# Expert stage of a transformer block: plain float32 weights streamed past stationary tokens, in place of stationary weights cut in two parts

**Profiler page.** How to read it: one execution, slowest core, us unless ns; L and a number is a source line. 1 busy time by engine, 2 the same in 40 slices (tenths; PEclk the granted TensorE clock), 3 DMA queues, 4 the chain that set the end, 5 groups by cost and what they waited for, 6 DMA issues and landing times.

```text
span 2248.4 us, 40140 instructions
## 1 busy us (share of the span) xinstructions
PE 1885.2 (84%) x15654; PEld 1678.8 (75%) x15654; DVE 1582.2 (70%) x1750; ACT 1306.8 (58%) x1752; POOL 866.6 (39%) x594
## 2 busy tenths in 40 slices
PE   5998789996990489889889898898988989889885
PEld 4797667765540389789789797887978979889784
DVE  4149968886639688678677776776866768667672
ACT  4136667775221267567576675765756657567572
POOL 1056610000210365364472553725527346264370
PEclk7999989997895699999998898998989989899897
DMA  5112564411441499899898898988989889889793
GB/s 173 29 41 89 133 154 86 81 54 38 161 168 60 132 305 329 275 289 313 267 332 256 274 310 254 327 263 274 311 254 300 287 263 322 256 273 310 243 291 89
DMA packets 442755, 487.07 MB, mean 217 GB/s; under 512 B 12368, under 2 KB 424656, under 8 KB 442496
## 3 DMA queue, kind: packets, MB, share of 16 engines
q1 hardware_dynamic: 433600, 456.35, 63.3%
q0 software_dynamic: 9088, 29.83, 6.1%
HBM read 456.31 MB, written 34.01 MB: 218 GB/s over the span
## 4 chain that ended last, share of the span: by engine, by line
PE 60%; POOL 14%; DVE 10%; ACT 7%; issue 7%; DMA 1%; POOLq 0%; DVEq 0%; ACTq 0%; SPq 0%
PE PS L1563 14%; PE PS L1584 12%; PE PS L1566 7%; PE PS L1587 6%; POOL a_hl L619 5%; PE PS L1372 3%; PE PS L1505 3%; POOL act_f L616 3%; ACT w_hi L873 3%; PE PS L1348 2%; PE PS L1333 2%; POOL sums L596 2%; PE PS L1424 2%; POOL a_bf L617 2%; PE PS L1404 2%
## 5 line engine op out<-in xcount | busy, mean ns | idle before, releaser
L1212 DVE TENSOR_TENSOR w_lo<-raw,w_hi 128x2048 bf16<-128x2048 f32 x384 | 893.1, 2326 | 149.2 <-ACT w_hi L873 141.6
L873 ACT ACTIVATE w_hi<-raw 128x2048 fp32r<-128x2048 f32 x384 | 732.1, 1907 | 2.4 <-issue 2.4
L1563 PE MATMUL PS<-x_hl,w_hi 128*128 128x260 f32 x4096 | 617.2, 293 | 2.0 <-DVE x_bf L1254 1.3
L1563 PEld LDWEIGHTS PS<-x_hl,w_hi 128*128 128x128 f32 x4096 | 521.2, 189 | 7.1 <-DVE gu L1225 3.0
L1584 PE MATMUL PS<-a_hl,w_hi 128*128 128x260 f32 x2048 | 330.2, 320 | 114.8 <-POOL a_hl L619 106.4
L1584 PEld LDWEIGHTS PS<-a_hl,w_hi 128*128 128x128 f32 x2048 | 299.1, 220 | 118.4 <-issue 117.0
L1566 PE MATMUL PS<-x_bf,w_lo 128*128 128x130 bf16 x4096 | 328.7, 222 | 0.0
L616 POOL TENSOR_TENSOR act_f<-silu,gu 128x260 f32<-128x260 f32 x112 | 141.3, 1262 | 389.3 <-ACT silu L890 389.3
L619 POOL TENSOR_TENSOR a_hl<-act_f,a_hl 128x260 fp32r<-128x260 f32 x112 | 268.7, 2399 | 14.2 <-ACT a_hl L897 12.0
L1566 PEld LDWEIGHTS PS<-x_bf,w_lo 128*128 128x128 bf16 x4096 | 238.5, 98 | 26.0
L901 ACT ACTIVATE ypart<-PS 128x130 f32<-128x130 f32 x128 | 35.7, 279 | 266.2 <-PE PS L1587 266.2
(11 more groups left out here) (169 smaller groups left out, 2665.0 us busy)
## 6 DMA issues: line engine op xcount, KB each, us to landing
raw<-in_w_gate SPq DMA_DIRECT2D x128, 1024.0 KB, 5.7
raw<-in_w_up SPq DMA_DIRECT2D x128, 1024.0 KB, 8.2
raw<-in_w_down SPq DMA_DIRECT2D x128, 1024.0 KB, 7.4
stk<-parts POOLq DMA_DIRECT2D x24, 520.0 KB, 9.3
w_raw<-in_w_in SPq DMA_DIRECT2D x12, 512.0 KB, 4.4
parts<-stage SPq DMA_DIRECT2D x16, 346.0 KB, 2.9
w_out_r<-in_w_out SPq DMA_DIRECT2D x2, 2048.0 KB, 17.7
sums<-out_half SPq DMA_DIRECT2D x16, 256.0 KB, 2.0
```

The source lines that it names most:

```text
L873: act.activation(w_hi[c % CUT][:, 2048 * h:2048 * h + 2048], raw[c % RAW][:, 2048 * h:2048 * h + 2048], ACT.Copy).then_inc(hi_ready, 1)
L1212: dve.tensor_tensor(w_lo[c % CUT][:, cols], raw[c % RAW][:, cols], w_hi[c % CUT][:, cols].bitcast(F32), ALU.subtract).then_inc(lo_ready, 1)
L1563: pe.matmul(PS[:, bank, 0:2 * CAP], hi[:, k, f * P:(f + 1) * P], x_hl[:, k, :], start=k == 0, stop=False, skip_group_check=True)
```

**Timings so far.**

| | before |
|---|---|
| time, median of 3 | 2255.55 us |
| profiled execution, its span | 2248.4 us |
| PE busy | 1885.2 us, 84% |
| PE weight load busy | 1678.8 us, 75% |
| DVE busy | 1582.2 us, 70% |
| ACT busy | 1306.8 us, 58% |
| POOL busy | 866.6 us, 39% |
| DMA | 487.07 MB, mean 217 GB/s |
| cut on ACT, L873 | 384 x 1907 ns, 732.1 us |
| cut on DVE, L1212 | 384 x 2326 ns, 893.1 us |
| matmuls L1563, L1584 | 4096 x 293 ns, 2048 x 320 ns |
| matmuls L1566, L1587 | 4096 x 222 ns, 2048 x 238 ns |

**Task.**

```python
def _expert_choice_ffn(h, w_router, w_gate, w_up, w_down):
    B, L, D = h.shape                                  # 1, 1040, 1024
    cap = EXPERT_CAPACITY_FACTOR * L // N_EXPERTS      # 130
    aff = jax.nn.softmax(jnp.einsum('bld,de->ble', h, w_router).astype(jnp.float32), axis=-1)
    gates, idx = lax.top_k(jnp.swapaxes(aff, 1, 2), cap)
    xg = jax.vmap(lambda hb, ib: hb[ib])(h, idx)
    a = jax.nn.silu(jnp.einsum('becd,edf->becf', xg, w_gate)) * jnp.einsum('becd,edf->becf', xg, w_up)
    y = jnp.einsum('becf,efd->becd', a, w_down) * gates[..., None].astype(h.dtype)
    return jax.vmap(lambda ib, yb: jnp.zeros((L, D), yb.dtype).at[ib.reshape(-1)].add(yb.reshape(-1, D)))(idx, y)
```

**Change tried.** Nothing is cut any more. The 128 first tokens of an expert are the stationary operand (`xT`), and raw float32 weights stream past as 512 columns at a time. Chunks are still 2 MB, but of 4 KB rows, in a ring of nine slots. The two left-over tokens are padded to 32 columns; their matmuls write four different groups of 32 partitions of one PSUM bank (gate and up, each in two halves of columns; for the down projection two blocks of rows times two halves, summed afterwards). The activations come out with tokens on partitions and are transposed for the down projection; the output needs no transpose. The loops over experts are unrolled, and GpSimd only gathers and scatters.

```diff
-SLOT = 8 * 512
+SLOT = 4 * 1024
-RAW, CUT = 4, 3
+RING = 9
+HALF, HN = FF // 2, 512
+CH = 12
+Q = 32
+A_BANK, B_BANK, R_BANK, T_BANK = 0, 2, 4, 6
...
+            def load(n):
+                e, c = n // CH, n % CH
+                if c < 8:
+                    h, part, up = c // 4, (c % 4) // 2, c % 2
+                    src = (w_gate, w_up)[up][0, e, 512 * part:512 * part + 512, HALF * h:HALF * h + HALF]
+                else:
+                    src = w_down[0, e, 512 * (c - 8):512 * (c - 8) + 512, :]
+                sp.dma_start(w_slot[n % RING][:], src.rearrange("(k p) n -> p k n", p=P)).then_inc(s_w[n % RING], 16)
...
+            for n in (1, 2, 4, 5, 6, 7):
+                load(n)
...
+            load(8)
+            for n in range(RING, E * CH):
+                sp.wait_ge(chunk_done, n - RING + 1)
+                load(n)
...
-            def cut_hi(e, c, h, first=False):
...
-            def cut_lo(e, c, h):
...
+            def silu_main(e, h):
+                act.wait_ge(gate_done, 2 * e + h + 1)
...
+                act.activation(a_main[h][:, :], two_banks(A_BANK), ACT.Silu).then_inc(silu_ready, 1)
...
+            def hidden(e, h):
+                dve.wait_ge(silu_ready, 2 * e + h + 1)
+                dve.wait_ge(up_done, 2 * e + h + 1)
+                dve.tensor_tensor(a_main[h][:, :], two_banks(B_BANK), a_main[h][:, :], ALU.mult).then_inc(a_ready, 1)
...
+            def pair(e, h, part):
+                n = CH * e + 4 * h + 2 * part
+                w_g = weights(n)
...
+                for k in range(4):
+                    for c in range(2):
+                        ins = pe.matmul(PS[:, A_BANK + c, :], xT[:, 4 * part + k, :], w_g[:, k, HN * c:HN * c + HN],
+                                        start=part == 0 and k == 0, stop=part == 1 and k == 3)
...
+                if h == 1 and part == 0:
+                    a_transposes(e, 0)
+                w_u = weights(n + 1)
...
+                for k in range(4):
+                    for c in range(2):
+                        ins = pe.matmul(PS[:, B_BANK + c, :], xT[:, 4 * part + k, :], w_u[:, k, HN * c:HN * c + HN],
+                                        start=part == 0 and k == 0, stop=part == 1 and k == 3)
...
+                for k in range(4):
+                    for g in range(4):
+                        w, c = (w_g, w_u)[g // 2], g % 2
+                        ins = pe.matmul(PS[Q * g:Q * g + Q, R_BANK + h, :], xT_rest[:, 4 * part + k, :],
+                                        w[:, k, HN * c:HN * c + HN], start=part == 0 and k == 0,
+                                        stop=part == 1 and k == 3)
+                ins.then_inc(chunk_done, 2)
...
+            def expert(e):
                 for h in range(2):
...
+                    for part in range(2):
+                        pair(e, h, part)
+                down_main(e, 0)
+                a_transposes(e, 1)
+                down_rest(e, 0)
+                a_rest_transposes(e, 1)
+                down_main(e, 1)
+                down_rest(e, 1)
+                down_main(e, 2)
+                down_rest(e, 2)
+                if e + 1 < E:
+                    x_transposes(e + 1)
+                down_main(e, 3)
+                down_rest(e, 3)
```

More of the change, by code:

```diff
@@ L204, in block_kernel, with next_at @@
         mi = mi.bitcast(U32)
[L206 to L211, removed]
-            here = place[0]
[L213 to L227, removed]
+        w_slot = [at(f"w_slot{i}", i * 4 * SLOT, [4, 1024]) for i in range(RING)]
+        place = [RING * 4 * SLOT]
+        def next_at(name, shape):
+            here = place[0]
+            place[0] += -(-int(np.prod(shape)) * 4 // 32) * 32
+            return at(name, here, shape)
+        xg, xgx, y_sb, yx_sb, y_odd = (next_at(n, [D]) for n in ("xg", "xgx", "y", "yx", "y_odd"))
+        xT, xT_rest = next_at("xT", [KD, P]), next_at("xT_rest", [KD, Q])
+        a_main = [next_at(f"a_main{h}", [HALF]) for h in (0, 1)]
+        a_rest = [next_at(f"a_rest{h}", [HN]) for h in (0, 1)]
+        aT, aT_rest = next_at("aT", [FT, P]), next_at("aT_rest", [FT, Q])
         assert place[0] <= SMALL
@@ L304, in block_kernel @@
                              "ids_tr", "route_ready"))
[L305 to L313, removed]
+        s_w = [sem(f"s_w{i}") for i in range(RING)]
+        s_gath, s_gathx, rest_zero, moe_tr, act_took, dve_took = (
+            sem(n) for n in ("s_gath", "s_gathx", "rest_zero", "moe_tr", "act_took", "dve_took"))
+        gate_done, up_done, chunk_done, silu_ready, silu_rest_ready, a_ready, a_rest_ready = (
+            sem(n) for n in ("gate_done", "up_done", "chunk_done", "silu_ready", "silu_rest_ready", "a_ready",
+                             "a_rest_ready"))
+        y_done, y_taken, y_odd_taken, yx_sum, yx_ready = (
+            sem(n) for n in ("y_done", "y_taken", "y_odd_taken", "yx_sum", "yx_ready"))
+        s_scat, s_scatx, s_out = (sem(n) for n in ("s_scat", "s_scatx", "s_out"))
         STEPS = HEADS * NT
@@ L404, in _ @@
                              ).then_inc(s_half, 16)
[L406 to L422, removed]
+            def load(n):
[6 more added lines that the diff above has]
+                sp.dma_start(w_slot[n % RING][:], src.rearrange("(k p) n -> p k n", p=P)).then_inc(s_w[n % RING], 16)
             sp.wait_ge(scores, 6 * NT)
-            load(0, 0)
+            load(0)
             sp.wait_ge(scores, 8 * NT)
-            load(0, 3)
+            load(3)
             sp.wait_ge(pv_third, 3 * TRIOS)
@@ L462, in _ @@
             sp.wait_ge(wo_done, NT)
[L463 to L467, removed]
+            for n in (1, 2, 4, 5, 6, 7):
+                load(n)
+            for b in range(2):
+                sp.wait_ge(s_table[b], 16 * ((NT + 1 - b) // 2))
+                sp.wait_ge(s_sums[b], 16 * ((NT + 1 - b) // 2))
+            sp.wait_ge(h2_ready, NT)
+            load(8)
+            for n in range(RING, E * CH):
+                sp.wait_ge(chunk_done, n - RING + 1)
+                load(n)
             sp.wait_ge(s_scat, 16 * E)
@@ L576, in gather @@
             def gather(e):
[L578 to L581, removed]
+                if e:
+                    pool.wait_ge(moe_tr, USES * (e - 1) + XT_USES)
+                    pool.wait_ge(s_gath, 16 * e)
+                    pool.wait_ge(s_gathx, 16 * e)
@@ L582, in gather @@
+                pool.indirect_dma_start(xg[:, :], None, table, bass.IndirectOffsetOnAxis(ap=idx[:, 0, e:e + 1], axis=0)
                                         ).then_inc(s_gath, 16)
[L583 removed]
+                pool.indirect_dma_start(xgx[0:CAPX, :], None, table,
+                                        bass.IndirectOffsetOnAxis(ap=idx[0:CAPX, 1, e:e + 1], axis=0)
                                         ).then_inc(s_gathx, 16)
[L585 removed]
@@ L587, in scatter @@
-            def scatter(e, first):
-                if not first:
+            def scatter(e):
+                if e:
                     pool.wait_ge(s_scat, 16 * e)
                     pool.wait_ge(s_scatx, 16 * e)
[L592 to L596, removed]
+                pool.wait_ge(y_taken, e + 1)
+                pool.indirect_dma_start(sums, bass.IndirectOffsetOnAxis(ap=idx[:, 0, e:e + 1], axis=0), y_sb[:, :], None,
@@ L597, in scatter @@
                                         compute_op=ALU.add).then_inc(s_scat, 16)
-                pool.indirect_dma_start(sums, bass.IndirectOffsetOnAxis(ap=sidx[0:CAPX, 1:2], axis=0), yx_sb, None,
-                                        compute_op=ALU.add).then_inc(s_scatx, 16)
-                pool.sem_clear(sidx_set)
+                pool.wait_ge(yx_ready, e + 1)
+                pool.indirect_dma_start(sums, bass.IndirectOffsetOnAxis(ap=idx[0:CAPX, 1, e:e + 1], axis=0),
+                                        yx_sb[0:CAPX, :], None, compute_op=ALU.add).then_inc(s_scatx, 16)
@@ L609, in _ @@
             pool.wait_ge(route_ready, 4)
[L610 to L628, removed]
-                    gather(e + 1)
[L630 to L642, removed]
+            pool.memset(xgx[0:Q, :], 0.0).then_inc(rest_zero, 1)
+            pool.wait_ge(rest_zero, 1)
+            gather(0)
+            for e in range(E):
+                if e + 1 < E:
+                    gather(e + 1)
+                scatter(e)
             pool.wait_ge(s_scat, 16 * E)
@@ L882, in silus @@
-            def silus(e, c, first=False):
-                if c == 0 and not first:
-                    act.wait_ge(a_pool, 3 * (CG - 1) * e)
-                elif c == 1 and not first:
-                    act.wait_ge(a_dve, e)
-                elif c >= 2:
-                    act.wait_ge(a_pool, 3 * (CG - 1) * e + 3 * (c - 2) + 3)
-                act.wait_ge(gu_ready, 2 * CG * e + 2 * c + 2)
-                act.activation(silu[c % 2][:], gu[c % 2][:, :, 0, :], ACT.Silu).then_inc(silu_ready, 1)
@@ L923, in expert @@
-            def expert(e, n=2, last=False):
-                for c in range(CH):
```

(307 more changed lines are left out.)

105 lines of the change are left out of this document (11 added, 94 removed).

**After the run.** Run time went up by 12.7%.

The changed kernel takes 2540.94 us (median of 4 runs, 2533.4 to 2541.73) against 2251.82 us before in the same runs: a ratio of 1.127, 95% interval 1.1245 to 1.1296. It takes 12.7% longer; 1815 us, 19.5% less than before, was forecast.

What follows compares the result with a forecast made beforehand. Transfers and TensorE, nearly equal near 65 us per expert, were to bound the kernel: 762 + 16 x 65 + 23 is 1825 us, less about 10 for chunks loaded early, so 1815 us, range 1740 to 1990.

Steps and rivals of the forecast that it cites:

- the price of a matmul: Expert stage on TensorE: a plain float32 matmul of 512 columns takes 0.45 us, from eight in 3.60 us.
- the 43 us of main calls: TensorE, per expert: 96 matmuls of 512 columns for the 128 tokens, at 0.45 us each, take 43 us.
- the 11 us of narrow ones: TensorE, per expert: 96 narrow matmuls for the left-over tokens, four column groups side by side, take 24 slots, 11 us.
- the forecast's own sum: TensorE, per expert: main matmuls 43, narrow 11 and transposes about 5 us make 59 us, 64 at a clock of 0.93.
- transfers and TensorE come out nearly equal: Expert stage: both need near 65 us per expert, and nine slots let them run at once.
- The transfers' term of the forecast: Weight loads, per expert: 25.2 MB at 415 GB/s take 61 us, plus 4 us for gathers and scatters.
- the cuts would leave the path: Expert stage: the change drops the cuts, low parts and sums that chained TensorE, ScalarE and VectorE; 91.4 us per expert before.
- Column groups side by side: Left-over tokens' matmuls on TensorE: four column groups run at once, so 96 narrow matmuls take 24 slots, 11 us per expert.
- the strongest way to the other side: Narrow matmuls not side by side: 43 us, TensorE 91 us per expert, kernel about 2350 us; chance of slower overall 0.09.
- a granted clock of 0.93: TensorE in the expert stage: at this clock its 59 us per expert become 64 us.

**Why the prediction was wrong.**

The main cause of the 289 us is the price of a plain float32 matmul on TensorE. A call of 512 columns is two instructions that start 0.43 us apart, so it takes 0.87 us, and an expert's 96 main calls (the 128 tokens against all its weights) take 83.6 us. With the narrow calls of the two left-over tokens, 21.7 us, and the transposes, 5 us, an expert needs 110.2 us, against 91.4 us before. That is 16 x 18.8 = 301 us more; the stage's first transposes start 12 us earlier (at 750.8 us instead of 762.5). When the main calls alone were changed to bfloat16, with all loads, slots and waits kept, the kernel took 1789.2 us instead of 2540.9 us.

- **The step that failed was the price of a matmul.** The forecast said that eight plain float32 matmuls of 512 columns take 3.60 us, 0.45 us each. The row of the kernel before was read as eight calls. It had eight instructions and four calls. The trace held the proof: the output projection makes 9 x 2 x 4 = 72 calls, and its line has 144 records in the view of that line of the kernel before:

```profile
L1505 PE MATMUL PS<-w_out_r,mix_r x144: 592/592/1190, 577.1 to 665.0; 128*128 128x512 f32 x128, 128*16 128x512 f32 x16
```

  The code has 9 groups of tokens, 2 halves of the columns and 4 heads there. So both the 43 us of main calls and the 11 us of narrow ones were sized at half: 83.6 and 21.7 us were measured. By the same row read as four calls, 0.90 us each, the forecast's own sum gives 86 + 22 + 5 = 113 us per expert at full clock and 762 + 16 x 113 + 23 = 2593 us, an estimate 2% above the measured time. The Trainium skill ("FP8 and Floating Point Precision", section "TensorE Precision Notes") says that true FP32 takes four passes through the array. The trace agrees: 0.87 us in float32 stands against 0.23 us for the same call in bfloat16, a factor of 3.8.

- **That transfers and TensorE come out nearly equal, near 65 us per expert, was wrong for the same reason.** TensorE was busy for 398.6 of 400 us, the transfers were 65% busy, and the loads waited for TensorE. With the main calls in bfloat16 the kernel took 1789.2 us, and with half of the main calls and the narrow ones left out 1787.9 us; in both the transfers set the end. The transfers' term of the forecast was right: 415 GB/s for the loads, taken from the faster slices of an early stretch, and 4 us for gathers and scatters made 65 us per expert. In those two runs all transfers together moved 402 GB/s and the loads 386 GB/s of it (308.9 MB in 800 us), so 25.2 MB in 65 us. The changed kernel never came to that limit.

- **That the cuts would leave the path was right and not worth much.** VectorE and ScalarE fell to 26% and 19% busy. But what they had bought was cheap products: a block of 128x128 weights against all 130 tokens took 0.188 us in three reduced-precision products, and takes 0.218 us in plain float32 against 128. (The forecast spoke of four products; the kernel before made three, two of them in one call of 260 columns.) Before, TensorE's own products at full clock were some 72 of the 91.4 us. The other 19 us were transposes, time at a lowered clock (0.93 was granted from 900 to 1300 us) and idle time (TensorE was busy for 350 of these 400 us). Removing the waits had at most these 19 us to give, and the products went from 72 to 105 us.

- **Column groups side by side: right.** The forecast let narrow calls that write four different groups of 32 partitions run at the same time, and gave as the strongest way to the other side that they run one after the other, about 2350 us. The kernel did end slower, but not that way. With all narrow calls in one group it took 3526.4 us, 985.5 us more than with four, and 16 of them took 13.85 us instead of 3.58 us. The Trainium skill ("TensorE: Matmul & The Clock Gate", Part 3) has narrow matmuls in different column tiles run concurrently, 2.38 times as fast for three; here four gave 3.9.

- **What the forecast did not dwell on: two tokens of 130 take a fifth of TensorE's time.** The narrow calls take 21.7 us per expert beside 83.6 us for the other 128. With them left out the kernel took 2245.5 us, 0.3% under the kernel before. So without the left-over tokens the new form would about break even, and with them it loses: their 295 us are as large as the whole loss. Before, they were 2 of the 130 tokens that streamed past each stationary block.

- **The clock.** The forecast's sum used a granted clock of 0.93, that of the kernel before. TensorE without pauses was granted 1.00 from 900 to 1700 us, which made the loss smaller than it would have been at 0.93.

**What to carry to other kernels.**

Before a matmul row is used as a price, compare its records with the calls that the code makes there: here a plain float32 matmul was two records and took 3.8 times as long as a bfloat16 one, while transposes of 128x128 float32 and calls in float32r or bfloat16 were one record each. A split into reduced-precision products can be cheaper on TensorE than plain float32 (here 0.188 against 0.218 us a block), so price both from rows before the helpers on other engines are removed for their own busy time. A stationary side of 128 leaves every remainder to a second stream of all the weights, even where column groups share it four ways.

**What the runs showed of the hardware that was not expected.**

- In the run with bfloat16 main calls and in the one with half of the calls, all transfers together moved 402 GB/s over 800 us, gathers and scatters included. The loads, 2 MB each in 4 KB rows, were 386 GB/s of it; in the run with half of the calls they took 96.6% of the 16 engines' time, so 400 GB/s while they moved. Before, loads of 1 MB in 1 KB rows moved 330 MB in 1200 us with 85.9% of that time, 320 GB/s while they moved. How much of this is the longer row and how much the larger transfer was not separated.
- With bfloat16 main calls, eight of them took 3.41 us right after a wait of 3.14 us for a transfer, and the granted clock from 1066.01 to 1069.36 us was 0.54, near the 1.2 GHz level. Eight calls at 1060.89 us, after a wait of 1.68 us, took 1.98 us at a granted clock of 1.00, the 2.4 GHz level. The slower calls showed no cost in the total: the run with half of the float32 calls, with a clock of 0.95 instead of 0.93 from 900 to 1300 us, ended within 0.1% of it.
- Taking out an expert's narrow calls, 21.7 us, shortened it by 18.2 us: eight small calls left in their place took 1.5 us, and waits of 1.25 and 0.70 us came out that the narrow calls had covered, the second for a copy of VectorE's.
